# Each expert matrix loaded in four transfers of 512 KB instead of one of 2 MB

## The chip, the cores and the metric

The kernel runs on one core of one Trainium2 chip. The metric is the device time of the whole program in microseconds (us), as the median of several executions. The core has five engines that run side by side and wait for each other through semaphores: TensorE (PE in the profile; PEld is its weight load), VectorE (DVE), ScalarE (ACT), GpSimd (POOL) and SyncE (SP). Transfers between HBM and the on-chip memory are made by 16 DMA engines that all queues share. Nearly all transfers here are issued by SP; GpSimd issues the indirect ones (gathers of rows, and adds of rows), on a queue of its own.

## The reference

One step of a decoder layer for 1032 tokens (1024 of a prompt and 8 sampled ones), 1024 channels, all in float32. The layer has an input projection, a gated convolution and a latent attention side by side, an output projection and a layer norm, and then a mixture of experts with a second layer norm. Only the experts matter for the change:

```python
D_MODEL, N_GROUPS, EXP_PER_GROUP, TOP_K, D_EXPERT = 1024, 4, 8, 2, 512   # 32 experts
# lg, le: logits of the group and of the expert; each token takes 2 experts of its best group
def run_block(args):
    e, toks, w = args
    xb = x_pad[toks]
    h = jax.nn.silu(xb @ w_gate[e]) * (xb @ w_up[e])
    return (h @ w_down[e]) * w[:, None]
y = zeros((t + 1, D_MODEL)).at[slot_tok].add(yb.reshape(n_slots, D_MODEL))[:t]
return _layernorm(DN_ALPHA * h + y, ln2_g, ln2_b)
```

Each expert has three matrices, w_gate and w_up (1024 x 512) and w_down (512 x 1024), 2 MB each, so the 32 experts hold 201 MB that have to be read once.

## The kernel before

The stages follow each other on TensorE: projections and prompt attention to about 500 us, the sampled tokens' attention over the cache with the convolution's work between to about 840, the branches and the output projection to about 1100, then the router, and from about 1135 us the experts. Everything before the experts is untouched by the change.

**Experts.** They are sorted by the number of their tokens, and a list (RANK) mixes large, middle and small ones in the order of work. Expert n is the n-th in that order. For each, GpSimd gathers its rows of h_rows (L886; up to 128 rows of 4 KB), TensorE turns them (L1473), multiplies them with w_gate and w_up (L1478 for a full expert, which starts on w_gate alone; L1483/L1484 and L1491 for smaller ones, which need both at once), turns the hidden rows (L1498) and multiplies them with w_down (L1504, L1510, L1516). VectorE (L2569, L2573) and ScalarE (L1830, L1832) weight the result, and GpSimd adds its rows to `sums` in HBM (L891), one add after the other. When all adds have landed, SP reads `sums` back in transfers of 512 KB (L789), and the second layer norm follows and writes y (L793). TensorE's order is: products of expert n, turning of n + 1's rows, w_down of n - 1, turning of n's hidden rows.

**The ring of matrices.** Ten places of 2 MB in the on-chip memory (`ring_at`, RING = 10) take the 96 matrices in turn; matrix j = 3n + m is expert n's w_gate, w_up or w_down (m = 0, 1, 2) and goes to place j mod 10. SP issues them in this order (L743), each after TensorE has finished with the matrix ten places earlier (the wait in `load_matrix` on g_done, u_done or d_done). Experts 1 and 2 are fixed, so their matrices are asked for early (expert 1 near 962 us, expert 2 near 1104); expert 0 follows at 1111 and the rest in order, at addresses that SP loads from the sorted list (L762). TensorE waits for matrix j by the count of its place's semaphore, `landed(j)`: 16 for each matrix that has been there. In a partition a matrix is one run of 4096 floats (16 KB), in HBM and on the chip alike, since the partition takes 8 (or 4) whole neighbouring rows.

Of the kernel before, what the change touches and what calls it, by code (L numbers as in the profile page):

```python
# [85 lines left out]
def build(nc, a):  # L86
    ctx = ExitStack()
    with ctx:
        def sem(name):
            return ctx.enter_context(nc.semaphore(name))  # L90
# [5 lines left out]
        def at(off, *shape):  # L96
            n = int(np.prod(shape))
            v = arena[:, off:off + n]
            if len(shape) == 2:
                v = v.rearrange("p (a b) -> p a b", b=shape[1])  # L100
            if len(shape) == 3:
                v = v.rearrange("p (a b c) -> p a b c", b=shape[1], c=shape[2])
            return v
# [121 lines left out]
        MAT = KD * FE  # L225
        ring_at = [Z0, Z0 + MAT, Z3 - 64 - 2 * MAT] + [Z3 + i * MAT for i in range(6)] + [Z3 - 64 - MAT]
# [169 lines left out]
        we_ld = [sem(f"we_ld{i}") for i in range(6)] + wgate_ld  # L396
        WE_BASE = [0] * 6 + [16 * (NH // 2 + KD // 2)] * 4
# [103 lines left out]
        RING = len(ring_at)  # L501
# [21 lines left out]
        def ring(j):  # L523
            v = at(ring_at[j % RING], MAT)
            return v.rearrange("p (k n) -> p k n", n=D if j % 3 == 2 else FE)

        def landed(j):
            return WE_BASE[j % RING] + 16 * (j // RING + 1)

        w_in = a["w_in"][0].rearrange("(k p) n -> p k n", p=P)  # L530

# [49 lines left out]
        def _(sp):  # L581
# [153 lines left out]
            def matrix(m, e):  # L735
                return a[("w_gate", "w_up", "w_down")[m]][0, ds(e, 1)].rearrange("o (p k) n -> p (o k) n", p=P)

            def load_matrix(j, e):

                if j >= RING:  # L740
                    n, m = divmod(j - RING, 3)
                    sp.wait_ge((g_done, u_done, d_done)[m], n + 1)
                sp.dma_start(ring(j), matrix(j % 3, e)).then_inc(we_ld[j % RING], 16)  # L743

            for m in range(3):
                load_matrix(3 + m, 0)
# [9 lines left out]
            for m in range(3):  # L756
                load_matrix(6 + m, 1)
# [3 lines left out]
            def expert_at(n):  # L761
                return sp.value_load(order[0:1, RANK[n]:RANK[n] + 1].bitcast(I32), min_val=0, max_val=NE - 1)  # L762

            e = expert_at(0)
            load_matrix(0, e)
            load_matrix(1, e)
            sp.wait_ge(ws_dve, 1)
            load_matrix(2, e)
            for n in range(3, NE):
                e = expert_at(n)  # L770
# [5 lines left out]
            with sp.If(sp.value_load(ov_on[0:1, 0:1].bitcast(I32), min_val=0, max_val=1)):  # L776
                with sp.Fori(0, NOVER) as o:
                    on = sp.value_load(ov_on[0:1, ds(o, 1)].bitcast(I32), min_val=0, max_val=1)
                    with sp.If(on):
                        e = sp.value_load(ov_e[0:1, ds(o, 1)].bitcast(I32), min_val=0, max_val=NE - 1)  # L780
# [151 lines left out]
        def _(pe):  # L932
# [595 lines left out]
            def gate_up(n):  # L1528

                pe.wait_ge(we_ld[3 * n % RING], landed(3 * n))  # L1530
                pe.wait_ge(te_act, n + 1)
                pe.wait_ge(te_dve, n + 1)
                pe.wait_ge(gm_dve, n)
                if full(n):
                    up(2, ring(3 * n), n % 2).then_inc(g_done, 1)
                    pe.wait_ge(we_ld[(3 * n + 1) % RING], landed(3 * n + 1))
                    pe.wait_ge(hu_dve, n)
                    up(3, ring(3 * n + 1), n % 2).then_inc(u_done, 1)
                else:
                    pe.wait_ge(we_ld[(3 * n + 1) % RING], landed(3 * n + 1))  # L1540
                    pe.wait_ge(hu_dve, n)
                    if rest(n):
                        g, u = up_rest(ring(3 * n), ring(3 * n + 1), n % 2, rest_at(n))
                    if not low(n):
                        g, u = up_halves(ring(3 * n), ring(3 * n + 1), n % 2)
                    g.then_inc(g_done, 1)
                    u.then_inc(u_done, 1)
# [1115 lines left out]
```

## Time and profile before

| | |
|---|---|
| median of 3 runs (lowest to highest) | 1728.58 us (1725.63 to 1732.63) |
| profiled execution: span of its instructions | 1724.0 us |
| TensorE busy | 1657.2 us (96%) |
| VectorE, ScalarE, GpSimd busy | 38%, 20%, 9% |
| DMA: bytes, mean rate | 337.67 MB, 196 GB/s |
| DMA packets; under 8 KB | 104410; 87924 |
| SP's queue (q1) | 276.22 MB, 42.4% of the 16 engines' span |
| GpSimd's queue (q0) | 55.78 MB, 10.7% |
| chain that ended last | PE 91%, DMA 5% |

The page gives no time of the profiled execution apart from its span; the median of the runs is 4.6 us above that span. The page cuts the span in 40 slices of 43.1 us; a digit is a busy share in tenths, the DMA digits that of the 16 engines together. A granted clock of 1.00 is TensorE at 2.4 GHz, 0.50 is 1.2 GHz. For an issue of a transfer the profile gives its time on SP and the time from issue to landing, which includes the queue in front of it. The DMA share of a short stretch can come out a little over 1, as packets are counted where they start.

### The profile page before, as it was taken

To read this page: it belongs to the slowest core of one execution; us is meant where nothing else is said; L and a number is where in the kernel's file an instruction comes from. 1 tells how busy PE (TensorE), PEld (TensorE's weight loads), DVE (VectorE), ACT (ScalarE), POOL (GpSimd) and SP (SyncE) were. 2 spreads that over 40 slices of the span, in tenths; PEclk is the share of its full clock that TensorE was granted. 3 is DMA by queue.
4 is the path that set the end of the run, shared out by engine and by line. 5 is a ranking of instruction groups with operands and counts; after the bars stand their busy time and mean duration, and the time that the engine had idled before them with its cause. 6 is when DMAs were issued, how large, how long until landed. Compare 5 with 4: busy or idle time off the path is not lost.

```text
span 1724.0 us, 22514 instructions
## 1 busy us (share of the span) xinstructions
PE 1657.2 (96%) x9293; PEld 1015.9 (59%) x9294; DVE 657.7 (38%) x1382; ACT 348.0 (20%) x679; POOL 163.5 (9%) x169
## 2 busy tenths in 40 slices
PE   8999999999999999999999999999999999999990
PEld 5556777777777666666688555554444444444440
DVE  1446454545542323232577654621121212121225
ACT  1113232223231222212212011111111111111115
POOL 1000000000003321121000000011111111111110
PEclk9999999999999999999899999999999999999995
DMA  7200121211017554342362522578999999999975
GB/s 228 61 21 20 50 62 50 59 53 50 23 64 209 190 170 142 123 158 88 128 218 75 210 104 79 202 302 327 374 394 375 393 397 386 386 390 391 390 289 202
DMA packets 104410, 337.67 MB, mean 196 GB/s; under 512 B 24378, under 2 KB 68482, under 8 KB 87924
## 3 DMA queue, kind: packets, MB, share of 16 engines
q1 hardware_dynamic: 89572, 276.22, 42.4%
q0 software_dynamic: 13568, 55.78, 10.7%
q10 hardware_dynamic: 1168, 4.23, 0.6%
q8 instruction: 75, 1.23, 0.3%
q14 instruction: 27, 0.22, 0.0%
HBM read 307.90 MB, written 35.51 MB: 199 GB/s over the span
## 4 chain that ended last, share of the span: by engine, by line
PE 91%; DMA 5%; DVE 2%; issue 1%; ACT 1%; SPq 0%; POOL 0%; DVEq 0%; POOLq 0%; ACTq 0%
PE psum L1058 12%; PE psum L1172 10%; PE psum L1478 8%; PE psum L1483 7%; PE psum L1360 6%; PE psum L1375 5%; PE psum L1510 4%; PE psum L1504 4%; PE psum L1099 4%; PE psum L962 3%; PE psum L1211 3%; PE psum L1072 2%; DMA arena<-in_w_up 2%; PE psum L1117 2%; PE psum L1491 2%; PE psum L1106 2%
## 5 line engine op out<-in xcount | busy, mean ns | idle before, releaser
L1058 PE MATMUL psum<-arena 128*128 128x258 f32 x896 | 215.3, 384 | 0.0
L1172 PE MATMUL psum<-arena 128*128 128x344 f32 x576 | 182.3, 458 | 0.0
L1058 PEld LDWEIGHTS psum<-arena 128*128 128x128 f32 x896 | 162.8, 190 | 27.9 <-issue 7.0
L1483 PE MATMUL psum<-arena 128*64 128x512 f32 x320 | 141.6, 595 | 0.7 <-ACT arena L1809 0.7
L1484 PE MATMUL psum<-arena 128*64 128x512 f32 x320 | 141.6, 595 | 0.0
L1478 PE MATMUL psum<-arena 128*128 128x512 f32 x320 | 139.8, 595 | 0.2 <-DVE arena L2559 0.2
L1172 PEld LDWEIGHTS psum<-arena 128*128 128x128 f32 x576 | 103.2, 190 | 53.0 <-issue 11.2
L1478 PEld LDWEIGHTS psum<-arena 128*128 128x128 f32 x320 | 60.0, 190 | 72.6 <-issue 72.1
L1360 PE MATMUL psum<-arena 128*128 128x258 f32 x448 | 99.7, 387 | 0.9 <-ACT arena L1766 0.9
L1375 PE MATMUL psum<-arena 128*128 128x512 f32 x224 | 99.2, 595 | 0.0
L1360 PEld LDWEIGHTS psum<-arena 128*128 128x128 f32 x448 | 86.5, 193 | 14.2 <-issue 1.3
L1483 PEld LDWEIGHTS psum<-arena 128*64 128x64 f32 x320 | 42.2, 137 | 85.3 <-issue 84.4
L855 POOL DMA_INDIRECT arena<-in_cache_ckv,arena x32 | 30.2, 945 | 620.8 <-DVE arena L2058 455.1
L2151 DVE COPY arena<-psum 128x512 f32<-128x512 f32 x64 | 44.3, 691 | 112.6 <-PE psum L1211 112.2
L1510 PE MATMUL psum<-arena 128*64 128x512 f32 x320 | 73.1, 598 | 0.0
L1099 PE MATMUL psum<-arena 96*128 96x512 f32 (+3 forms) x192 | 72.2, 488 | 0.0
L1504 PE MATMUL psum<-arena 128*128 128x512 f32 x160 | 71.2, 598 | 0.0
L1375 PEld LDWEIGHTS psum<-arena 128*128 128x128 f32 x224 | 41.5, 190 | 47.4 <-issue 47.3
L1720 ACT COPY arena<-psum 128x512 f32<-128x512 f32 x64 | 37.5, 585 | 144.7 <-PE psum L1211 144.7
L1211 PE MATMUL psum<-arena 128*128 128x128 f32 x512 | 66.3, 273 | 0.0
L891 POOL DMA_INDIRECT sums<-arena x32 | 47.7, 1492 | 189.6 <-ACT arena L1832 88.4
L1211 PEld LDWEIGHTS psum<-arena 128*128 128x128 f32 x512 | 59.2, 141 | 10.2
(391 smaller groups left out, 2147.8 us busy)
## 6 DMA issues: line engine op xcount, KB each, us to landing
arena<-in_w_gate SPq DMA_DIRECT2D x32, 2048.0 KB, 20.6
arena<-in_w_up SPq DMA_DIRECT2D x32, 2048.0 KB, 26.3
arena<-in_w_down SPq DMA_DIRECT2D x32, 2048.0 KB, 32.6
arena<-in_w_in SPq DMA_DIRECT2D x33, 512.0 KB, 4.9
gates<-arena SPq DMA_DIRECT2D x16, 516.0 KB, 6.0
arena<-gates SPq DMA_DIRECT2D x16, 516.0 KB, 6.4
arena<-in_x_prompt SPq DMA_DIRECT2D x16, 512.0 KB, 4.6
arena<-in_w_o SPq DMA_DIRECT2D x1, 4096.0 KB, 17.0
```

Of the source, the lines that this page charges most:

```text
L962: ins = mm(psum[0:m, 3 * s + b, 0:SP3], wring[:, slot, k, 0:m], xT[:, k, b * SP3:(b + 1) * SP3], start=(k == 0), stop=(k == KD - 1))
L1058: ins = mm(psum[:, BANK[name[0]], 0:QT], held, moved, start=(k == 0 and name in ("X1", "V6", "Y5")), stop=(k == 3), skip_group_check=True)
L1099: ins = mm(psum[:, 2 * hh + b // 512, 0:w], qT[0:QK, hh, i * P:(i + 1) * P], kT[0:QK, hh, b:b + w], start=True, stop=True)
L1172: ins = mm(psum[:, FB + t, 0:SP3], wring[:, u, k, :], xT[:, k, t * SP3:(t + 1) * SP3], start=(k == 0), stop=(k == KD - 1))
L1211: ins = nc.tensor.transpose(psum[:, c, r * P:(r + 1) * P], kn[par][:, G, r0 + r, c * P:(c + 1) * P], ident)
L1360: ins = mm(psum[:, 3 * g + "XYV".index(name[0]), 0:QT], held, moved, start=(k == 0 and name in ("X1", "V6", "Y5")), stop=(k == 1), skip_gr ...
L1375: ins = mm(psum[:, 2 * (n % 2) + c, :], mT[:, k, t * P:(t + 1) * P], wo_sb[:, k, c * 512:(c + 1) * 512], start=(k == 0), stop=(k == KD - 1))
L1478: ins = mm(psum[:, bank, :], xgT[:, xpar, k, :], w[:, k, :], start=(k == 0), stop=(k == KD - 1))
L1483: g = mm(psum[0:64, 2, :], xgT[:, xpar, k, 0:64], wg[:, k, :], start=(k == 0), stop=(k == KD - 1))
L1484: u = mm(psum[64:P, 3, :], xgT[:, xpar, k, 0:64], wu[:, k, :], start=(k == 0), stop=(k == KD - 1))
L1504: ins = mm(psum[:, 5 + n, :], hhT[:, par, k, :], w[:, k, n * 512:(n + 1) * 512], start=(k == 0), stop=(k == 3))
L1510: ins = mm(psum[64 * n:64 * n + 64, 5 + n, :], hhT[:, par, k, 0:64], w[:, k, n * 512:(n + 1) * 512], start=(k == 0), stop=(k == 3))
```

## The change

A matrix is asked for in four transfers, each of a quarter of a partition's columns (1024 floats, 4 KB) in all 128 partitions. All four count on the same semaphore, so a matrix is there at 64 instead of 16. The order of the matrices, the ring, the waits before an issue and everything that reads a matrix stay as they are.

```diff
         def landed(j):
-            return WE_BASE[j % RING] + 16 * (j // RING + 1)
+            return WE_BASE[j % RING] + 64 * (j // RING + 1)
...
                 if j >= RING:
                     n, m = divmod(j - RING, 3)
                     sp.wait_ge((g_done, u_done, d_done)[m], n + 1)
-                sp.dma_start(ring(j), matrix(j % 3, e)).then_inc(we_ld[j % RING], 16)
+                whole, src = at(ring_at[j % RING], MAT), matrix(j % 3, e).rearrange("p k n -> p (k n)")
+                for c in range(4):
+                    run = slice(c * MAT // 4, (c + 1) * MAT // 4)
+                    sp.dma_start(whole[:, run], src[:, run]).then_inc(we_ld[j % RING], 16)
```

On SP's queue, where an expert's three matrices are issued (the expert's number is loaded first; `arena` is the on-chip memory), the order before is:

```order
156 L762 TENSOR_LOAD arena
157 L762 ISA x2
158 L743 ISA
159 L743 DMA arena<-in_w_gate 128x4096
160 L743 DMA arena<-in_w_up 128x4096
```

and now:

```order
156 L765 TENSOR_LOAD arena
157 L765 ISA x2
158 L746 ISA
159 L746 DMA arena<-in_w_gate 128x1024
160 L746 ISA
161 L746 DMA arena<-in_w_gate 128x1024
162 L746 ISA
163 L746 DMA arena<-in_w_gate 128x1024
164 L746 ISA
165 L746 DMA arena<-in_w_gate 128x1024
166 L746 DMA arena<-in_w_up 128x1024 x4
167 L746 DMA arena<-in_w_down 128x1024 x4
```

Each issue of 4096 columns has become four of 1024, with an address instruction (ISA) ahead of each of w_gate's; nothing changes place. On the other engines only the counts that TensorE waits for are different.

## Rows read from the trace of the kernel before

**Rows 1.** The page, the DMA lines of part 2 and a line of part 6.
```profile
DMA  7200121211017554342362522578999999999975
GB/s 228 61 21 20 50 62 50 59 53 50 23 64 209 190 170 142 123 158 88 128 218 75 210 104 79 202 302 327 374 394 375 393 397 386 386 390 391 390 289 202
...
arena<-in_w_up SPq DMA_DIRECT2D x32, 2048.0 KB, 26.3
```

**Rows 2.** Windows: stretch, length, busy us of each engine, PEclk, DMA share, GB/s.
```profile
1185.20:1187.80 2.60, 2.60 (x9) 1.27 (x8) 0.11 (x1) 0.11 (x1) 0.00 (x0) 1.00 0.00 0
...
1205.00:1605.00 400.00, 395.70 (x2150) 174.31 (x2152) 78.49 (x132) 58.81 (x116) 59.13 (x47) 1.00 1.00 387
```

**Rows 3.** Landing of the w_up issued at 1203.7 (expert 6) and 1534.0 (25).
```profile
DMA to landing us min/median/max: 16.0/16.0/16.0
...
DMA to landing us min/median/max: 32.9/32.9/32.9
```

**Rows 4.** Chain, TensorE's timeline, its waits from 1130 on, a window of 3.4 us.
```profile
1566.98 37.44 DMA arena<-in_w_up
...
1567.07 1.29 PE L1491 MATMUL psum<-arena 128*32 128x256 f32 x20
...
1604.66 5.27 PE L1491 MATMUL psum<-arena 128*32 128x256 f32 x64 [4.24 <-DMA arena<-in_w_up]
...
PE psum L1491 <- DMA arena<-in_w_up: 4.2, 1, 4.2
...
1604.60:1608.00 3.40, 3.34 (x32) 1.80 (x36) 0.00 (x0) 0.00 (x0) 0.00 (x0) 0.50 0.98 389
```

**Rows 5.** Last w_up (issued 1643.0), last w_down (1643.4), TensorE's products with them.
```profile
DMA to landing us min/median/max: 26.0/26.0/26.0
...
DMA to landing us min/median/max: 32.7/32.7/32.7
...
1672.69 3.66 PE L1491 MATMUL psum<-arena 128*32 128x256 f32 x64
...
1679.48 1.93 PE L1516 MATMUL psum<-arena 128*32 128x256 f32 x32 [0.60 <-ACT arena L1816]
```

**Rows 6.** Windows with full DMA engines and no indirect transfers.
```profile
964.00:978.00 14.00, 13.93 (x54) 6.32 (x53) 9.02 (x18) 1.41 (x4) 0.00 (x0) 1.00 1.02 436
867.00:874.50 7.50, 7.50 (x36) 6.56 (x35) 4.38 (x11) 2.32 (x3) 0.00 (x0) 1.00 1.02 416
...
1694.00:1702.00 8.00, 0.00 (x0) 0.00 (x0) 5.79 (x10) 7.91 (x19) 0.00 (x0) 0.50 1.02 412
...
860.50:863.00 2.50, 2.50 (x14) 2.17 (x13) 1.32 (x3) 1.14 (x3) 0.00 (x0) 1.00 1.02 377
```

**Rows 7.** Timeline of SP's queue: start, us, issue.
```profile
864.55 9.79 SPq L714 DMA_DIRECT2D arena<-in_router_w_expert  x1
...
1104.00 0.43 SPq L743 DMA_DIRECT2D arena<-in_w_up  x1
1104.48 0.43 SPq L743 DMA_DIRECT2D arena<-in_w_down  x1
1111.01 0.36 SPq L743 DMA_DIRECT2D arena<-in_w_gate  x1
...
1187.83 0.34 SPq L743 DMA_DIRECT2D arena<-in_w_gate  x1
```

**Rows 8.** Landing of the gathers of 128 rows issued at 1162.3 and 1406.4.
```profile
DMA to landing us min/median/max: 4.3/4.3/4.3
...
DMA to landing us min/median/max: 11.2/11.2/11.2
```

**Rows 9.** Chain (adds 28 and 29) and VectorE's timeline (expert 29's rows).
```profile
1663.40 12.27 DMA sums<-arena
...
1676.53 5.73 DMA sums<-arena
...
1673.20 0.75 DVE L2573 TENSOR_SCALAR arena<-psum,arena 64x512 f32<-64x512 f32 x1
```

## The prediction

> **What bounds the kernel now.** I read the page first. TensorE is busy for 96% of the span, so most of the run is its own work, and the change touches none of that. The second thing to see is the DMA line [rows 1]: its digits are low for two thirds of the span, and then 9 in eleven slices in a row, at 374 to 397 GB/s but for the last. That stretch is the expert stage, and the expert matrices are its transfers (32 each of w_gate, w_up and w_down, 2048 KB each). So the stage has two full resources, and the question is which one ends last.
>
> The stretches [rows 2] show it. From 1185.2 to 1187.8 us the DMA engines are idle; from 1205 to 1605 their share is 1.00, at 387 GB/s. The time from issue to landing of a w_up matrix then tells how long the queue is: 16.0 us for the one of expert 6, 32.9 for expert 25 [rows 3] and 37.44 for expert 27 [rows 4] (experts counted from 0). A queue that grows for 400 us means that TensorE frees ring places faster than the engines fill them; the lead that the ring of ten gave is eaten up. The end of that lead is visible. Expert 25's w_up was issued at 1534.0 and landed at 1566.9, and TensorE began on it at 1567.07: 0.2 us to spare. Expert 27's landed at 1604.42, and TensorE waited 4.2 us for it, the only wait for a matrix in the stage [rows 4]. So from 1188 to 1604 the time is set by DMA work. After that the last 13 matrices get easier: the last w_up lands at 1643.0 + 26.0 = 1669.0 and is wanted at 1672.7, and the last w_down lands at 1643.4 + 32.7 = 1676.1 and is wanted at 1679.5 [rows 5]. They have 3.7 and 3.4 us to spare.
>
> **Part 1: runs of 4 KB instead of 16 KB.** The bytes are the same, and the ring, the order and the waits are the same. What changes is how fast the 16 engines move a matrix while they are full. The trace of before holds both kinds in stretches with a DMA share of 1.02 [rows 6]. From 964 to 978 it is expert 1's three matrices in 16 KB runs, with a residual tile or two among them: 436 GB/s. From 1694 to 1702 it is the rows of `sums` read back and the first rows of y written, in 4 KB runs and transfers of 512 KB, which is the new form: 412 GB/s. In 867 to 874.5 it is one 4096 KB transfer (w_o) in 4 KB runs: 416 GB/s. A matrix is 2.097 MB, so it costs 2.097/0.436 = 4.81 us in the old form and 2.097/0.412 = 5.09 us in the new one, 0.28 us more; by the w_o row it is 5.04, 0.23 more. I take 0.25 us a matrix, about 5%. The ends: nothing below (a gain is weighed as a rival), and above 2.097/0.377 = 5.56, that is 0.75 us more, by the stretch 860.5 to 863, where the transfers are 516 KB in runs of 4128 B. That is the same size of transfer but an odd length of run, so I stay near the other two rows.
>
> How many matrices count: all that stand between the last idle moment of the DMA engines and the landing on which TensorE waits. The engines were last idle just before expert 5's w_gate was issued at 1187.83 [rows 2, 7]. Expert 4's last matrix was in before that with 2.6 us of idle behind it, so its extra hides. From expert 5's w_gate to expert 27's w_up there are 22 x 3 + 2 = 68. The wait already existed at that landing, so nothing is left to absorb the delay: 68 x 0.25 = **+17.0 us**. TensorE will also wait at earlier experts now. The queue grew from 16.0 to 32.9 us in 19 experts, 0.9 us each; with 3 x 0.25 more it grows by 1.65 and is at 33 us ten experts after expert 6, near expert 16. Its clock may fall again after each such wait. It fell after the wait of before: the granted clock is 0.50 (1.2 GHz) in the 3.4 us from 1604.6, against 1.00 (2.4 GHz) in the stage [rows 2, 4]. I cost the new falls at nothing, since the next landing and not TensorE ends those experts. Without that cover each would cost half of 3.4, 1.7 us. From 1604 to the end 12 more matrices precede the last w_up: 12 x 0.25 = 3.0 us against 3.7 to spare, and 13 x 0.25 = 3.3 against 3.4 for the last w_down. Both are just hidden.
>
> The Trainium skill speaks against so large a price. Its page "DMA: Bandwidth & Descriptors", section Specifications, gives 512 B or more as the size for line rate, and its section "Why small descriptors are slow (HBM only)" puts the fixed overhead at about 3 cycles a packet, with 32 B a cycle: 4 x (128 + 3) = 524 cycles against 515, 1.7%. By that, as an estimate from the page, a matrix costs 0.08 us more and the term is 5.7 us and not 17. The trace does not agree: rows 6 show 5 to 6% between the two forms.
>
> **Part 2: four times as many transfers to issue.** SP's order has four issues where one stood, and an address instruction more ahead of three of w_gate's four. SP needs some 0.47 us from one to the next [rows 7], so an expert's twelve take about 5.6 us instead of 1.4, of the (1604 - 1188)/22 = 19 us that an expert takes. SP has nothing else to do there. A queue of 16 to 37 us covers it that the last quarter of a matrix enters 1.4 us late; and where the queue is short (experts 3 to 5) a quarter takes 4.9/4 = 1.2 us to move, longer than the 0.47 us until the next is issued. Cost 0. At the start of the stage, expert 2's w_up went out at 1104.00, so its twelve now end near 1109.2, before SP's release at 1111.01 for expert 0's w_gate. Expert 2's three matrices and expert 0's first two then land up to 5 x 0.25 = 1.3 us later. Bounds 0 to +1.3; I take 0, as TensorE waits on no matrix there now: rows 4 have one wait for w_up in all from 1130 on.
>
> **Part 3: other traffic between finer runs.** Row gathers and adds (GpSimd's queue) share the engines. A gather of 128 rows took 4.3 us when the engines were idle and 11.2 us beside matrices [rows 8], 6.9 us more for 8 rows an engine. That is 0.86 us a row, the order of a 16 KB run of the other queue (0.60 us at 436/16 GB/s), as if each row had to let such a run pass. Behind 4 KB runs a quarter of it should be left, 1.7 us. It matters at one place: the chain at the end runs through the adds [rows 9]. Add 28 was issued at 1663.40 and took 12.27 us beside the last matrices; add 29 came after it at 1676.53, while its own rows had been ready since 1673.95 (VectorE, rows 9). With add 28 some 5 us shorter, add 29 is set by its rows instead and starts at about 1674.8, with the 0.86 us that lie between add 28's landing (1675.67) and add 29's start. The three adds behind it follow in step. **-1.7 us**.
>
> **The sum** against the profiled execution: 1724.0 + 17.0 + 0 - 1.7 = 1739.3 us of span. The median of the runs, 1728.6, lies 4.6 us above that span, so I add 4.6: 1743.9, **1744 us**, +0.9%.
>
> **Rivals.**
> 1. *The run length costs nothing:* each engine starts a run while the one before still drains. For it: 436 and 412 GB/s are from stretches of 14 and 8 us with other work in them. Against: both 4 KB rows agree within 1%, at a full share. Time: 1728.6 - 1.7 = 1727. Chance 0.14. The Trainium skill's packet overhead (same page as above), 5.7 us, would give 1733 by the same sum and would be no change as well.
> 2. *Faster: finer runs make the mixing cheaper.* In 1205 to 1605 the engines moved 387 x 400 = 154.8 MB; at the unmixed 436 GB/s that is 355 us, so 45 us go where matrices, gathers and adds mix. If short runs recovered more than 17 us of it, the DMA engines would be ahead again. The gain is capped by what TensorE lost to them, 4.2 us of wait and 1.7 us at the low clock, and the 1.7 us of part 3: 1728.6 - 7.6 = 1721. It decides from a recovery of 17 us of the 45. For it: the loss arises only where the queues mix. Against: nothing shows it to depend on the run. Chance 0.06, half of it for a gain beyond the cap, from the other adds at the end.
> 3. *Slower than forecast: the odd-run price.* Each quarter ends with its own completion, and the 516 KB transfers at 377 GB/s are of that kind too. With 0.45 us a matrix, between the forecast's price and this one: 68 x 0.45 = 30.6, and the last w_down comes 13 x 0.45 - 3.4 = 2.5 late: 1728.6 + 30.6 + 2.5 - 1.7 = 1760; with the whole 0.75 us 1728.6 + 51 + 6.4 - 1.7 = 1784. Against: rows 6 have 412 GB/s with completions of 512 KB transfers in it. Chance 0.15.
> 4. *Issue or completion is paid transfer by transfer.* SP was held up to 9.79 us in one issue when the queue was full of short runs [rows 7]. That happens with the engines at a share of 1.02, so it costs nothing by itself; it would cost from the point where the queue runs empty behind a held SP. If it ran empty for one issue of 0.47 us a matrix, that is 68 x 0.47 = 32 us: 1728.6 + 32 + 2.8 (the last w_down, 13 x 0.47 - 3.4) - 1.7 = 1762. Against: a quarter takes longer to move than to issue. Chance 0.02.
>
> **How the numbers follow.** Forecast 0.63, rivals 0.14, 0.06, 0.15, 0.02. A measurement of this kernel tells about 0.5% from no change, that is 1720 to 1737. The forecast's own range is 1740 to 1750 (0.20 to 0.33 us a matrix); its lower tail, 0.04, falls under 1737 and joins "same". Slower: 0.59 + 0.15 + 0.02 = 0.76. Same: 0.14 + 0.04 + 0.03 of rival 2 = 0.21. Faster: 0.03. The range leaves out a tenth on either side: 1729 to 1760.
>
> **What would show it.** Matrices' stretch 1205 to 1605: share still 1.00, GB/s down from 387 to about 387 x 6.1/6.35 = 372 (a matrix takes (1604.4 - 1188)/68 = 6.1 us there). Packets of 16 KB and over nearly gone from the page. TensorE's waits for w_up: 4.2 us in one becomes 15 to 20 us in several, from near expert 16. The last adds: add 28 under 9 us, and gathers beside matrices near 6 us. SP: twelve issues an expert, some of them several us long, nothing late behind them. The prediction is wrong if GB/s stays at 385 or more (rival 1 or 2), if the share of the DMA engines falls below 0.97 while TensorE waits (rival 4), or if the waits begin before expert 10 (rival 3).

## The result

The changed kernel takes 1736.99 us (median of 9 runs, 1734.40 to 1743.26); the kernel before, in the runs beside it, 1730.63 us (9 runs, 1725.63 to 1732.63). The medians are 6.4 us apart. The ratio over all these runs is 1.0048, with a 95% interval of 1.0034 to 1.0063; that is 8.3 us or 0.5% slower, just at what a measurement of this kernel can tell from no change, but its interval leaves out 1. Forecast were 1744 us and 0.9%: the direction and the place were right, the size was about twice what was measured.

The two profiled executions are 10.3 us apart (spans of 1724.0 and 1734.3 us); the one of before happened to be among its fastest, so the traces show a little more than the 8.3 us of the ratio.

The page after, its head and its DMA lines (columns as in [rows 1]):

```profile
span 1734.3 us, 23162 instructions
...
PE 1657.8 (96%) x9293; PEld 1016.1 (59%) x9294; DVE 657.7 (38%) x1382; ACT 347.8 (20%) x679; POOL 163.0 (9%) x169
...
GB/s 231 57 21 20 49 62 49 62 49 50 49 38 207 201 164 134 122 162 83 162 191 66 221 97 85 235 291 334 368 390 378 374 380 380 371 378 376 374 328 201
DMA packets 145888, 337.73 MB, mean 195 GB/s; under 512 B 28987, under 2 KB 73091, under 8 KB 141685
```

TensorE's own work is the same to 0.6 us. The bytes are the same; packets under 8 KB rose from 87924 to 141685, and the rest fell from 16486 to 4203, which but for 5 is the 12288 runs of 16 KB that are gone (96 matrices of 128 runs). Of the new packets 4609 are under 512 B; the 288 transfers more, with 16 engines each, make 4608, so each engine seems to get one small packet at the end of a transfer. In the trace those have 4 B and take 9 ns in the median, which is next to nothing. The rate in the expert stage fell by some 10 GB/s. Windows of the changed kernel (columns as in [rows 2]):

```profile
1186.80:1188.00 1.20, 1.20 (x6) 0.64 (x5) 0.06 (x1) 0.06 (x1) 0.00 (x0) 1.00 0.01 3
1205.00:1605.00 400.00, 394.35 (x2129) 174.41 (x2129) 76.80 (x129) 56.93 (x112) 57.92 (x46) 0.99 1.02 378
964.00:978.00 14.00, 13.93 (x54) 6.45 (x53) 8.92 (x20) 1.41 (x4) 0.00 (x0) 1.00 1.02 394
1611.80:1618.40 6.60, 4.01 (x40) 2.22 (x44) 0.00 (x0) 0.00 (x0) 0.67 (x1) 0.50 1.00 345
```

The engines are still idle just before expert 5's matrices [rows 2], so what the first experts pay more is hidden, as forecast. After that their share is full and the rate is 378 GB/s against 387. (The third row, 394 GB/s, holds expert 1's matrices, as the row of 436 in [rows 6] does. It is no clean price of the runs: the rate dips while SP is still issuing them, when 4 KB packets take 187 ns in the mean (964.5 to 967); from 968 to 978 it is 161.) TensorE now waits for w_up five times instead of once; its timeline, with the wait in brackets:

```profile
1410.38 1.93 PE L1494 MATMUL psum<-arena 128*32 128x256 f32 x32 [0.21 <-DMA arena<-in_w_up]
...
1466.49 2.79 PE L1494 MATMUL psum<-arena 128*32 128x256 f32 x24 [3.68 <-DMA arena<-in_w_up]
...
1575.63 2.58 PE L1494 MATMUL psum<-arena 128*32 128x256 f32 x44 [1.77 <-DMA arena<-in_w_up]
...
1614.39 3.21 PE L1494 MATMUL psum<-arena 128*32 128x256 f32 x28 [5.40 <-DMA arena<-in_w_up]
...
1683.91 2.37 PE L1494 MATMUL psum<-arena 128*32 128x256 f32 x40 [1.03 <-DMA arena<-in_w_up]
```

These are experts 16, 19, 25, 27 and 31. Expert 27's w_up lets TensorE start at 1614.39, against 1604.66 before [rows 4]: 9.7 us later, and that shift goes through to the end almost unchanged: add 28 is issued 10.1 us later, and SP reads `sums` back at 1701.30 instead of 1691.09, 10.2 us later. Expert 31's products start 11.2 us later than in [rows 5], but the chain that ended last does not go through them.

### The profile page after: what moved, and what is told of

Its sections match the earlier page's. It is cut to its first block, busy times and chain, and to the rows that moved or that the text cites. A ratio compares the mean times of both kernels' runs of the same rounds, so it can differ in the third digit from the quotient of the medians.

```text
span 1734.3 us, 23162 instructions
## 1 busy us (share of the span) xinstructions
PE 1657.8 (96%) x9293; PEld 1016.1 (59%) x9294; DVE 657.7 (38%) x1382; ACT 347.8 (20%) x679; POOL 163.0 (9%) x169
## 2 busy tenths in 40 slices
DMA packets 145888, 337.73 MB, mean 195 GB/s; under 512 B 28987, under 2 KB 73091, under 8 KB 141685
## 4 chain that ended last, share of the span: by engine, by line
PE 79%; SPq 12%; DMA 4%; DVE 2%; issue 2%; ACT 0%; POOL 0%; DVEq 0%; POOLq 0%
PE psum L1061 12%; SPq L746 11%; PE psum L1175 10%; PE psum L1363 6%; PE psum L1378 5%; PE psum L1481 5%; PE psum L1486 4%; PE psum L1102 4%; PE psum L965 3%; PE psum L1214 3%; PE psum L1075 2%; PE psum L1507 2%; DMA arena<-in_w_up 2%; PE psum L1120 2%; PE psum L1513 2%
## 5 line engine op out<-in xcount | busy, mean ns | idle before, releaser
L1175 PEld LDWEIGHTS psum<-arena 128*128 128x128 f32 x576 | 103.2, 190 | 53.0 <-issue 11.2
L1723 ACT COPY arena<-psum 128x512 f32<-128x512 f32 x64 | 37.4, 585 | 148.4 <-PE psum L1214 142.3
L1214 PEld LDWEIGHTS psum<-arena 128*128 128x128 f32 x512 | 59.2, 141 | 10.2
```

What stands on the lines that cost most here:

```text
L1175: ins = mm(psum[:, FB + t, 0:SP3], wring[:, u, k, :], xT[:, k, t * SP3:(t + 1) * SP3], start=(k == 0), stop=(k == KD - 1))
L1214: ins = nc.tensor.transpose(psum[:, c, r * P:(r + 1) * P], kn[par][:, G, r0 + r, c * P:(c + 1) * P], ident)
```

## The experiments

In the first four the theory to be tested was that each of the 16 engines pays a price for each separate run that it moves, so that cutting the runs costs, and not the number of transfers, their issue or their completions. Ratios are to the kernel before, run beside it on the same chip.

**Two transfers, runs of 4 KB.** Quarters 0 and 2 go in one transfer, 1 and 3 in the other.

```diff
-                for c in range(4):
-                    run = slice(c * MAT // 4, (c + 1) * MAT // 4)
-                    sp.dma_start(whole[:, run], src[:, run]).then_inc(we_ld[j % RING], 16)
+                for c in range(2):
+                    every = lambda v: v.rearrange("p (b a n) -> p a b n", b=2, a=2)[:, c]
+                    sp.dma_start(every(whole), every(src)).then_inc(we_ld[j % RING], 16)
```

> Each matrix in two transfers (quarters 0 and 2, quarters 1 and 3), every run still 4 KB. The change made the kernel 8.3 us slower (ratio 1.0048). Run theory (each engine pays for each run it moves, 24 more a matrix in both forms): the same as the change, +7 to +9 us, ratio 1.004 to 1.0055, and 372 to 380 GB/s in 1205 to 1605 us. Transfer theory (each further transfer costs, by its issue, its completion or SP being held): one further transfer instead of three, +2 to +4 us, ratio 1.001 to 1.002.

Measured: 1740.26 us, ratio 1.0071 (1.0058 to 1.0084), and 378 GB/s in 1205 to 1605. The transfer theory, with its 1.001 to 1.002, falls. The run theory's band is also missed, on the upper side: half as many transfers came out not cheaper but, if anything, dearer than the change (the two intervals overlap a little). Why is open; the order in which the addresses come is different too.

The traces allow a comparison that leaves out what happens before the experts, which moves by some us from one execution to the next. From SP's first issue for expert 5 to TensorE's start on expert 27's w_up it is 416.8 us in the kernel before, 426.3 in the change, 427.7 here, 417.5 in the next run (8 KB) and 448.2 in the one after it (2 KB). The order is that of the run lengths.

**Two transfers, runs of 8 KB.** As the change, with `range(2)` and halves.

> Each matrix in two transfers of half the columns, runs of 8 KB. Run theory: 8 further runs an engine and matrix instead of 24, a third of the price: +2 to +4 us, ratio 1.001 to 1.002. Transfer theory: one of three further transfers, also +2 to +4 us; this one sets the scale for the run above (same number of transfers, half the run length): by the run theory two_4k is some 5 us slower than this, by the transfer theory the same.

Measured: 1727.47 us, ratio 0.9990 (0.9981 to 1.0000), 386 GB/s. With the same number of transfers, runs of 4 KB take 14 us more than runs of 8 KB. So run length is what costs, and halving the runs once costs nothing that shows. That is less than the +2 to +4 us of both theories; why is open.

**Eight transfers, runs of 2 KB.** As the change, with `range(8)` and eighths.

> Each matrix in eight transfers, runs of 2 KB: 56 further runs an engine and matrix instead of 24. Run theory, linear in the number of runs: 56/24 x 0.14 = 0.33 us a matrix, x 68 = 22 us to expert 27's w_up and 1 us more behind it: +20 to +25 us, ratio 1.0115 to 1.0145. Transfer theory, linear in further transfers (7 instead of 3): +19 us. If the slack at the end hid part of the price, the ratio comes out above these lines; if SP can't issue 24 transfers an expert in time, the engines' share falls below 0.97 and the kernel is slower by much more.

Measured: 1763.62 us, ratio 1.0199 (1.0186 to 1.0212), 357 GB/s at a share of 1.04. That is +34 us, above the straight line of both theories, and the price per added run rises: none that shows for the first 8 runs an engine and matrix, 8.3 us for 24, 34 us for 56. TensorE waited 29.4 and 2.7 us for w_up, and the clock fell after several of these waits (mean 0.97 in the stretch). SP was not the bound, since the engines' share stayed full.

The four windows 1205 to 1605, in the order two_8k, two_4k, eight_2k, four_16k (the next experiment):

```profile
1205.00:1605.00 400.00, 399.90 (x2152) 176.45 (x2152) 78.27 (x132) 57.94 (x114) 58.70 (x47) 1.00 1.01 386
```
```profile
1205.00:1605.00 400.00, 390.91 (x2084) 172.98 (x2085) 75.45 (x127) 56.69 (x112) 56.93 (x45) 0.99 1.02 378
```
```profile
1205.00:1605.00 400.00, 378.09 (x1971) 167.55 (x1973) 71.91 (x120) 54.56 (x107) 54.27 (x43) 0.97 1.04 357
```
```profile
1205.00:1605.00 400.00, 287.15 (x1355) 124.52 (x1355) 49.00 (x82) 36.58 (x72) 37.89 (x30) 0.84 1.01 248
```

The last number of each, GB/s, falls with the run length from 387 (16 KB) over 386 and 378 to 357 at a share that stays full: the engines are as busy and move less. The trace has each packet with its time. From 1205 to 1600 the median packet of a matrix took 611 ns with 16 KB, 309 with 8 KB, 159 with 4 KB and 84 with 2 KB. So the same 16 KB take 611, 618, 636 and 672 ns; with 8 rows of 16 KB an engine and matrix, that is 0.06, 0.20 and 0.49 us a matrix more than whole runs.

**Four transfers, whole runs.** Each takes 32 of the 128 partitions, in runs of 16 KB.

```diff
-                    run = slice(c * MAT // 4, (c + 1) * MAT // 4)
-                    sp.dma_start(whole[:, run], src[:, run]).then_inc(we_ld[j % RING], 16)
+                    part = slice(32 * c, 32 * c + 32)
+                    sp.dma_start(whole[part, :], src[part, :]).then_inc(we_ld[j % RING], 16)
```

> Each matrix in four transfers of 32 partitions each, every run whole (16 KB). Run theory: no run is cut, so -1 to +2 us, ratio 0.9995 to 1.001, and 384 to 388 GB/s in 1205 to 1605. Transfer theory: as the change, +7 to +9 us, ratio 1.004 to 1.0055. A third outcome, clearly slower than either, would say that a transfer of 32 partitions spreads worse over the engines, and would leave the two theories open here.

Measured: 1997.08 us, ratio 1.153 (1.151 to 1.155): the third outcome. The executions scatter widely here, from 1961.73 to 2065.09 us, and the trace is of the quickest. The engines are fully busy and move 248 GB/s; the median packet of 16 KB takes 1120 ns instead of 611. So this run says nothing on the two theories; it says that cutting a transfer by partitions is far worse than cutting it by columns. The Trainium skill ("DMA: Bandwidth & Descriptors", section "Rules for kernel authors") advises against two transfers to disjoint partition halves since they only serialize; here, with quarters, they do not merely bring nothing but cost 36% of the rate.

**Which matrices count.** A pair: quarters only where the forecast had the price hidden, and only where it had it paid.

```diff
+        def parts(j):
+            return 4 if j < 15 or j >= 84 else 1      # outside; in the other kernel: 15 <= j < 84
         def landed(j):
-            return WE_BASE[j % RING] + 16 * (j // RING + 1)
+            return WE_BASE[j % RING] + 16 * sum(parts(i) for i in range(j % RING, j + 1, RING))
```

> Quarters (4 KB runs) only for the matrices of experts 0 to 4 and 28 to 31, whole matrices for experts 5 to 27. Counting theory (only the matrices between the last idle moment of the DMA engines at 1187.8 us and the landing that TensorE waits for count): 0 to +1 us, ratio 0.9995 to 1.001, the one wait for expert 27's w_up still 4 to 5 us. Rival (every one of the 96 matrices costs alike): 27/96 of the change's 8.3 us, +2.3 us, ratio 1.0014.

> The other half of the pair: quarters only for experts 5 to 27 (69 matrices). Counting theory: the whole of the change's +8.3 us but the part lost behind expert 27, +7 to +8 us, ratio 1.004 to 1.005. Every matrix alike: 69/96, +6 us, ratio 1.0035.

Measured: 1.0004 (0.9992 to 1.0016) outside, 1.0040 (1.0026 to 1.0053) inside. Nearly the whole effect sits in experts 5 to 27, as the counting has it. But the rival, every matrix alike (1.0014 and 1.0035), lies inside both intervals, so the times alone do not exclude it. The traces say more. From SP's first issue for expert 5 to the start on expert 27's w_up it is 418.1 us outside and 425.6 inside (416.8 before, 426.3 in the change); from there to the read-back of `sums` it is 86.3 and 87.1 (86.4 and 86.9). So 12 quartered matrices behind expert 27 lengthen nothing, the stretch between is where the time goes, and what experts 0 to 4 pay ends in the idle moment of the DMA engines, which the outside kernel has too.

**The price without anything that hides it.** Four kernels in which TensorE does one slice of each expert product, so that the DMA engines alone set the stage; in two of them gathers and adds are also cut to 16 rows.

```diff
-                for k in range(KD):            # down and its variants: range(4)
-                    ins = mm(..., start=(k == 0), stop=(k == KD - 1))
+                for k in range(1):
+                    ins = mm(..., start=(k == 0), stop=True)
...                                            # the "few" pair only
-                        gather_block(blk_tok, RANK[e], e % 2, xg_ld[e % 2], room(e))
+                        gather_block(blk_tok, RANK[e], e % 2, xg_ld[e % 2], 16)
-                    add_rows(RANK[e - 4], e % 2, rows_out, room(e - 4))
+                    add_rows(RANK[e - 4], e % 2, rows_out, 16)
```

> The kernel before with one slice of each expert product instead of 8 (w_gate, w_up) or 4 (w_down), so part of the experts' arithmetic is left out: TensorE is light there and the DMA engines alone set the stage. It is the base for the next. Expected: some 30 us faster than the kernel before, share 1.00, 385 to 392 GB/s from 1205 to 1605.

> The same cut of the products with the change's quarters. Some 90 matrices (all but those of experts 1 and 2) are now paid in full, nothing hides. If a matrix costs 0.14 us more in the mix with gathers and adds, as the change's landings say: +12 to +13 us against lean_16k. If it costs the 0.25 us that I forecast and something hid a part of it in the change: +20 to +23 us.

> As lean_16k, and each gather and add moves 16 rows instead of up to 128 (part of the experts' rows is left out): the matrices have the DMA engines nearly alone. About 426 to 430 GB/s in the stage, and some 40 us faster than lean_16k.

> As lean_16k_few with quarters. Mixing theory (short runs cost 0.2 us or more a matrix by themselves, and give 0.06 to 0.09 of it back where they mix with gathers and adds): +18 to +21 us against lean_16k_few over 90 matrices, well more than lean_4k against lean_16k. Rival (the price is 0.14 us with or without the other traffic): +12 to +13 us in both pairs.

| | 16 KB runs | 4 KB runs | difference |
|---|---|---|---|
| full gathers and adds, us | 1710.76 | 1719.49 | +8.7 |
| gathers and adds of 16 rows, us | 1639.85 | 1659.15 | +19.3 |

The ratios to the kernel before are 0.9900 (0.9875 to 0.9924) and 0.9952 (0.9935 to 0.9969) in the first row, 0.9486 (0.9467 to 0.9504) and 0.9595 (0.9579 to 0.9611) in the second. lean_16k gained 17 us on the kernel before and not 30; lean_16k_few lay 71 us below lean_16k and not 40, at 414 GB/s and not 426: I had the cost of the gathers and adds too small. The first pair's +8.7 us is also below both bands of its expectation (12 to 13 and 20 to 23); the second pair's +19.3 is in the band of the mixing theory. The pairs decide what they were made for. TensorE's starts on w_up show the price a matrix, for experts 5 and 31, with 78 matrices between; lean_16k, lean_4k, lean_16k_few and lean_4k_few in turn:

```profile
1194.47 1.08 PE L1491 MATMUL psum<-arena 128*32 128x256 f32 x8 [13.71 <-DMA arena<-in_w_up]
...
1662.48 1.08 PE L1491 MATMUL psum<-arena 128*32 128x256 f32 x8 [13.31 <-DMA arena<-in_w_up]
```
```profile
1198.21 1.08 PE L1494 MATMUL psum<-arena 128*32 128x256 f32 x8 [13.05 <-DMA arena<-in_w_up]
...
1672.35 1.08 PE L1494 MATMUL psum<-arena 128*32 128x256 f32 x8 [11.58 <-DMA arena<-in_w_up]
```
```profile
1188.96 1.08 PE L1491 MATMUL psum<-arena 128*32 128x256 f32 x8 [10.20 <-DMA arena<-in_w_up]
...
1594.07 1.08 PE L1491 MATMUL psum<-arena 128*32 128x256 f32 x8 [9.28 <-DMA arena<-in_w_up]
```
```profile
1193.94 1.08 PE L1494 MATMUL psum<-arena 128*32 128x256 f32 x8 [10.60 <-DMA arena<-in_w_up]
...
1613.86 1.08 PE L1494 MATMUL psum<-arena 128*32 128x256 f32 x8 [9.92 <-DMA arena<-in_w_up]
```

With few gathers and adds the 78 matrices take 405.1 us in whole runs and 419.9 in quarters: 14.8 more, 0.19 us a matrix. With all of them it is 468.0 and 474.1: 6.1 more, 0.08 a matrix. The mixing theory holds, and more strongly than I had put it: the short runs' own price is about 0.2 us a matrix (the packets' times above give 0.20), and beside the row traffic 0.06 (the change's 0.14) to 0.11 us of it comes back.

How it comes back shows in the last 20 us with matrices under way (the last w_down lands about 1 us after each window), in the same order of kernels:

```profile
1646.00:1666.00 20.00, 5.69 (x36) 2.07 (x28) 4.27 (x10) 3.07 (x7) 1.44 (x1) 0.50 0.63 228
```
```profile
1656.00:1676.00 20.00, 7.38 (x48) 3.23 (x44) 5.23 (x12) 3.72 (x9) 1.44 (x1) 0.50 0.83 312
```
```profile
1578.00:1598.00 20.00, 8.24 (x52) 3.46 (x52) 5.45 (x12) 3.99 (x10) 1.29 (x1) 0.50 0.98 412
```
```profile
1598.00:1618.00 20.00, 8.24 (x52) 3.45 (x52) 5.46 (x12) 3.99 (x10) 1.29 (x1) 0.50 0.99 397
```

With little row traffic all engines are busy to the end (0.98 and 0.99). With all of it and whole runs the share is 0.63 while the last matrices are still under way: some engines have finished and others have not. With quarters the share in that stretch is 0.83, the engines end closer together.

The trace shows this directly, since it keeps the time of each of the 16 counts that a transfer adds to its semaphore (64 for a matrix in quarters, of which the records lack up to 5). I read them as one count for each engine, put when it has moved its part. TensorE waits for the last count of a matrix; the mean over its counts says how far the engines are on the average. For expert 27's w_up, in us (the first two columns are counted from the same figure of expert 5's w_up, 66 matrices earlier):

| | to the mean count | to the last count | first to last count |
|---|---|---|---|
| before | 392.0 | 402.0 | 24.9 |
| the change | 402.5 | 408.5 | 19.6 |
| lean_16k | 387.9 | 401.1 | 36.4 |
| lean_4k | 400.7 | 405.7 | 17.7 |
| lean_16k_few | 341.9 | 343.5 | 3.6 |
| lean_4k_few | 354.5 | 356.1 | 8.7 |

On the average the engines pay the same for quarters with and without row traffic: 12.8 and 12.6 us in the lean pairs, 0.19 us a matrix (10.5 us in the change). What differs is the last count: 12.6 us later with little row traffic, but only 4.6 with all of it (6.5 in the change), because the slowest engine is less far behind. Of the 8.7 us in the last row some 5 are the four quarters that come one after the other, so with quarters the engines stand closer still than the column says. That the drift is smaller with short runs is shown. Why it is, is not: with short runs SP was also held in its issues (below). In two_8k SP was held as well (6.1 and 6.7 us for two halves) and the drift hardly changed (27.0 us from first to last count), which speaks for the run length and against the held SP, but does not settle it.

The rates fit: lean_16k moves 390 GB/s and lean_4k 377 (1182.7 to 1600.2 and 1185.1 to 1608.6), 3.4% apart, while the landings are only 1.3% apart.

**Faster than both?** 8 KB runs had cost nothing, so two kernels let TensorE start on a w_up at its first half: one with only w_up cut, one with every matrix cut in halves.

```diff
+                for c, ld in enumerate((we_ld[j % RING], up_ld[j // 3 % 4] if j % 3 == 1 else we_ld[j % RING])):
+                    run = slice(c * MAT // 2, (c + 1) * MAT // 2)
+                    sp.dma_start(whole[:, run], src[:, run]).then_inc(ld, 16)
...
             def up_rest(wg, wu, xpar, lo, n=None):
                 for k in range(KD):
+                    if n is not None and k == KD // 2:
+                        pe.wait_ge(up_ld[n % 4], UP_BASE[n % 4] + 16 * (n // 4 + 1))
```

> An attempt to be faster than both: w_gate and w_down whole, w_up in two transfers of 8 KB runs, each with a count of its own, and TensorE starts on a w_up when its first half is there (it waits for the second half before its fifth slice of channels). two_8k showed that 8 KB runs cost nothing measurable. If DMA bounds to the end, the half matrix (3 us) comes off the one wait of 4.2 us before expert 27 and perhaps the slow clock behind it: 1 to 3 us off, ratio 0.998 to 0.9995. If the wait only moves to the second half: no gain, ratio 1.000.

> The last attempt at a version faster than both: every matrix in two transfers of 8 KB runs as in two_8k (0.999, interval 0.998 to 1.000), and TensorE starts on a w_up when its first half is there, as in up_halves (1.000, interval 0.999 to 1.001). If 8 KB runs even out the 16 engines at almost no price, as the lean pairs suggest, the ratio is 0.998 to 0.9995 and the wait before expert 27 falls under 4 us. If the price of the runs eats what the evening out gives: 0.9995 to 1.001, no difference that can be measured.

Measured: up_halves 1729.03 us, ratio 0.9999 (0.9987 to 1.0011): no difference. all_halves 1725.93 us, ratio 0.9985 (0.9974 to 0.9997): 2.6 us faster than the kernel before. Its interval leaves out 1, but it overlaps that of two_8k (0.9981 to 1.0000), so the early start is not shown to add anything; and one of nine variants of the whole kernel could come out like that by chance. TensorE's waits for matrices, up_halves and all_halves (total, times, longest):

```profile
PE psum L1504 <- DMA arena<-in_w_up: 3.2, 1, 3.2
```
```profile
PE psum L1501 <- DMA arena<-in_w_up: 3.3, 3, 1.7
```

The first half does come earlier (3.2 us of wait instead of 4.2), but the whole kernel is not faster for it. In all_halves the longest wait is 1.7 us.

## Why the prediction was right or wrong

**What bounds the kernel: right, but for what the growing queue was.** DMA work between the idle moment at 1187.8 us and expert 27's w_up decided, at a full share. The wait there had left no slack, and a price of a fraction of a microsecond for each of 68 matrices went through to the end. The first new wait is at expert 16, as the growth of the queue said, but that is luck: it is 0.21 us, and with the 0.14 us a matrix that was measured the same sum would have named expert 19, where the first large wait (3.68 us) is.

The step read the growth of the time to landing, from 16.0 us at expert 6 to 37.4 at expert 27, as a lead that is eaten up. The counts of the trace of before say otherwise. The first count comes 12.5 us after the issue at expert 6 and 12.6 at expert 27; what grew is the time from the first to the last count, from 3.5 to 24.9 us. The queue in front of the quickest engine did not grow at all. The engines drift apart, and the wait at 1604 is for the slowest. (The page's digits also show ten slices of 9, not eleven.)

**Part 1, the price a matrix: the term that failed in size.** From SP's issue of expert 5's w_gate (1188.08) to TensorE's start on expert 27's w_up (1614.39) it is 426.3 us, against 416.8 before: 9.5 us or 0.14 us a matrix, where the step had 0.25 and 17.0 us. Two things went into that. The stretches of [rows 6] gave 0.23 and 0.28, where the lean pair with few rows, made for this, gives 0.19 and the packets' times 0.20: the row of 436 GB/s is too high, since 16 engines at 611 ns for 16 KB make 429, while the 412 of the 4 KB row is what 159 ns make. The other part is that the step took a price from stretches without indirect transfers and set it into a stage full of them. There the short runs even the engines out, and a landing, not a rate, is what TensorE waits for. Nor are the 9.5 us spread evenly: 3.0 of them are there at expert 5's own w_up, which lands 17.6 us after the stretch's first issue instead of 14.6 (two_4k 17.6, two_8k 14.8), and only 6.5 come from the 66 matrices behind it, 0.10 us each. Rival 2 had named the mixing (45 us of loss in it) and put it as all or nothing; it was the mixed case of forecast and rival that came about. The upper bound (0.75 us, from runs of 4128 B) was far off.

**"From 1604 to the end 3.0 us against 3.7 to spare": wrong, but without effect.** Expert 31's w_up made TensorE wait 1.03 us. It came 69.5 us after expert 27's, by TensorE's starts on the two; before, it was 64.6 us from landing to landing (1604.42 to 1669.0), so the 12 matrices took 4.9 us more and not 3.0. That puts expert 31's products 11.2 us later. But the chain that ended last leaves TensorE before them, at expert 29's w_down, so the wait cost nothing. The slow clock cost 0.4 us: the granted clock is 0.50 up to 1618.4, and expert 27's products take 5.67 us instead of 5.27.

**Part 2, the issues: nearly right in cost, wrong in how.** SP's timeline after:

```profile
1188.08 1.88 SPq L746 DMA_DIRECT2D arena<-in_w_gate  x4
1190.06 2.99 SPq L746 DMA_DIRECT2D arena<-in_w_up  x4
...
1604.05 5.32 SPq L746 DMA_DIRECT2D arena<-in_w_gate  x4
1609.47 7.87 SPq L746 DMA_DIRECT2D arena<-in_w_up  x4
1617.43 4.79 SPq L746 DMA_DIRECT2D arena<-in_w_down  x4
```

Four issues take the 1.9 us of the step only while the queue is short. Later they take 4 to 8 us, which is about the time that a matrix takes to move: SP is held until the queue in front of it has room, as it was for 9.79 us in [rows 7]. The chain of waits of the page has 11% on this line for that reason. With the engines' share full behind it, it costs nothing that shows (rival 4's condition, a queue that runs empty behind a held SP, never came about). Where the queue is empty, at the start, the issues may cost a little: from 1188 to 1190 the engines' share is 0.44 and was 0.77 (the first issue is 0.25 us later), and from 1190 to 1196, while SP still issues, 4 KB packets take 206 ns in the mean. That fits the 3.0 us above, but no run isolates it; two_4k, with half the transfers, has the same 3.0.

**Part 3, gathers and adds: the 1.7 us came and were lost again.** The gather of 128 rows issued at 1406.7 lands after 7.8 us instead of 11.2 [rows 8]; I had said about 6. Half of the 6.9 us that it paid beside whole runs are left and not a quarter, so the picture of a row that lets one run pass is not borne out. Add 28 takes 9.9 us (under 9 forecast, 12.27 before). At the end (GpSimd's timeline):

```profile
1673.51 1.58 POOL L894 DMA_INDIRECT sums<-arena  x1 [16.94 <-DVE arena L2576]
1684.91 1.44 POOL L894 DMA_INDIRECT sums<-arena  x1 [9.81 <-DVE arena L2576]
1693.46 1.33 POOL L894 DMA_INDIRECT sums<-arena  x1 [7.12 <-DMA sums<-arena]
1697.75 1.32 POOL L894 DMA_INDIRECT sums<-arena  x1 [2.96 <-DMA sums<-arena]
```

Add 29 is now released by its own rows (VectorE) and not by add 28, as the step had it: add 28 is issued 10.1 us later than before and add 29 only 8.4, the 1.7 us of the step. But add 29 now runs beside the last matrices (the last w_down lands at 1688.7, before at 1676.1, ahead of the add) and takes 7.7 us where it took 5.73 [rows 9]. From add 28's issue to the read-back of `sums` it is 27.8 us, and it was 27.7: nothing is gained in the end. The step had the start of add 29 right and put nothing for what the last matrices do to it.

So the measured sum is 9.7 us at expert 27, 0.4 for the slow clock and 0.1 for the adds: 10.2 us at the read-back, where the prediction had 17.0, 0 and -1.7.

**The rule of the Trainium skill** ("DMA: Bandwidth & Descriptors", section "Why small descriptors are slow (HBM only)") would have put the term at 5.7 us and the time at 1733 (an estimate from the page), nearer to 1737 than the forecast. Its price is not what was measured, though: a matrix alone costs 0.19 us more and not 0.08. That it came near is luck: it is too small, and the mix gives back part of the real price.

## What to carry to other kernels

Where a wait for a transfer has just become nonzero at the end of a long stretch at full DMA share, every per cent of DMA efficiency in that stretch is on the path; count the transfers from the last idle moment of the engines to that wait. Take the price of a transfer's form from a stretch with the same mix of traffic, and judge it by landings and not by GB/s, since a transfer lands with its slowest engine: a time from issue to landing that grows can be engines that drift apart, and not a longer queue. Cutting columns down to 8 KB a partition cost nothing that shows here, 4 KB cost 0.5% and 2 KB 2%; cutting by partitions cost 15%.

## What the runs showed of the hardware

- Four transfers of 32 partitions each, with 16 KB runs, moved 248 GB/s at a full share, where transfers of 128 partitions moved 387.
- A packet of a matrix took 611, 309, 159 and 84 ns in the median with 16, 8, 4 and 2 KB: the shorter the run, the more time for the same bytes.
- SP was held in its issues when many short runs were queued: late in the stage four quarters took 4 to 8 us to issue instead of 1.9, where in the kernel before a whole matrix at the same place took 0.3 to 0.4 us. With the engines' share full, no loss from that shows.
- Beside gathers and adds the 16 engines drift apart: the counts of one matrix, 3.5 us from first to last at expert 6, were 24.9 us apart at expert 27 in the kernel before, 36.4 in lean_16k and 3.6 with little row traffic. In the last 20 us the engines were 0.63 of their time busy with whole runs, 0.83 with quarters, 0.98 where there was little row traffic.
